# Latents that do not wait for cleared rows, and minima of a gated memory over one block

## The edit

The waits for the cleared rows move from the end of B to where `qC` and `kC` are first written, and a DMA that reads cleared rows takes the place of the two memsets. In ml, VectorE first forms, once for each direction, head and block, the least gate value of all blocks beyond it (`least_of`, `beyond`). A job's masked minimum then runs over its own 128 columns, starting from that value, and its exponential becomes two instructions: one straight from `a_row` for the other blocks, one for its own block.

```diff
@@ gpsimd_b
-            g.wait_ge(*after("cleared"))
@@ scalar_b, vector_b (the same line in each)
-            a.wait_ge(*after("cleared"))
@@ gpsimd_c
-            g.memset(qC[C_QK:, :, :], 0.0).then_inc(*GPSIMD.up())
-            g.memset(kC[C_QK:, :, :], 0.0).then_inc(*GPSIMD.up("C", "zero"))
+            g.wait_ge(*after("cleared"))
+            spare = P - C_QK
+            for dst in (qC, kC):
+                g.dma_start(dst[C_QK:, :, :].rearrange("p h t -> p (h t)"),
+                            x_dram[0:spare * C_HEADS * T // D, :].rearrange("(p r) d -> p (r d)", p=spare)).then_inc(
+                                *ZERO_IN.up("C", "zero"))
@@ scalar_c and vector_c, turned_heads (the same line in each)
+                a.wait_ge(*after("cleared"))
@@ scalar_ml, soft
-                t = att_ml.prob(i)[:, 0:att_ml.width(i)]
...
-                a.activation(t, t, ACT.Exp, bias=st_ml[:, n, w, 0, h:h + 1], scale=-1.0).then_inc(...)
+                if others:
+                    k0 = 0 if w == 0 else (n + 1) * P
+                    a.activation(t[:, others], a_row[:, w, h, k0:k0 + width - P], ACT.Exp, bias=bias,
+                                 scale=-1.0).then_inc(*SCALAR.up())
+                a.activation(t[:, own_block], t[:, own_block], ACT.Exp, bias=bias, scale=-1.0).then_inc(...)
@@ vector_ml
+            def least(v):
+                rows_of(1)(v)
+                for w in range(2):
+                    v.wait_ge(*after("ml", "a_row", w, 2))
+                    own(v, VECTOR).tensor_reduce(least_of[:, w], a_row[:, w].rearrange("p h (b t) -> p h b t", b=NB), AX_X,
+                                                 ALU.min).then_inc(*VECTOR.up())
+                    order = range(1, NB) if w == 0 else range(NB - 2, -1, -1)
+                    for n in order:
+                        far = n - 1 if w == 0 else n + 1
+                        ...   # beyond[n] = min(beyond[far], least_of[far]), 6 small instructions in all
-            vector_linear(v, "mq", empty, behind={0: sums, 1: rows_of(0), 2: rows_of(1)})
-            v.wait_ge(*after("ml", "a_row", 1, 2))
+            vector_linear(v, "mq", empty, behind={0: sums, 1: rows_of(0), 2: least})
...
-                mask = masks[:, 0, T - width:T] if w == 0 else masks[:, 1, 0:width]
-                own(v, VECTOR).tensor_tensor_reduce(t[:, 0:width], a_row[:, w, h, k0:k0 + width], mask, 1.0, 0.0, ALU.add,
+                mask = masks[:, 0, T - P:T] if w == 0 else masks[:, 1, 0:P]
+                own(v, VECTOR).tensor_tensor_reduce(t[:, own_block], a_row[:, w, h, n * P:(n + 1) * P], mask, 1.0,
+                                                    beyond[:, w, n, h:h + 1] if others else 0.0, ALU.add,
                                                     ALU.min, st_ml[:, n, w, 0, h:h + 1]).then_inc(*VECTOR.up("ml", "nm", i))
```

More of the change, by code:

```diff
@@ L267, in build @@
         NEAR_IN, T5_IN = ([landing(f"{n}{i}") for i in range(2)] for n in ("near", "t5_"))
-        WR_IN, CLEAR = landing("w_route"), landing("cleared")
+        WR_IN, CLEAR, ZERO_IN = landing("w_route"), landing("cleared"), landing("zero")
         SCATTER = [landing(f"scattered{i}") for i in range(8)]
@@ L1256, in vector_b @@
             meet(v, "B")
-            v.wait_ge(*after("cleared"))
         mem = region()
@@ L1453, in turned_heads @@
             def turned_heads(b):
+                v.wait_ge(*after("cleared"))
                 for side, dst in enumerate((qC, kC)):
@@ L2245, in build @@
         ex = mem.tile("ex", [P, 2, 2, M_HEADS])
+        least_of = mem.tile("least_of", [P, 2, M_HEADS, NB])
+        beyond = mem.tile("beyond", [P, 2, NB, M_HEADS])
         masks = Region(nc, hT_at, w_at).tile("masks", [P, 2, T])
@@ L2285, in tensor_ml, with own_and_others @@
             end("ml", "pe")
+        def own_and_others(w, width):
+            if w == 0:
+                return slice(width - P, width), slice(0, width - P) if width > P else None
+            return slice(0, P), slice(P, width) if width > P else None
         def scalar_ml(a):
@@ L2307, in soft @@
                 n, w, h = way_of[i]
-                t = att_ml.prob(i)[:, 0:att_ml.width(i)]
+                t, width = att_ml.prob(i), att_ml.width(i)
+                own_block, others = own_and_others(w, width)
+                bias = st_ml[:, n, w, 0, h:h + 1]
                 a.wait_ge(*after("ml", "nm", i))
-                a.activation(t, t, ACT.Exp, bias=st_ml[:, n, w, 0, h:h + 1], scale=-1.0).then_inc(*SCALAR.up("ml", "gated", i))
+                if others:
+                    k0 = 0 if w == 0 else (n + 1) * P
+                    a.activation(t[:, others], a_row[:, w, h, k0:k0 + width - P], ACT.Exp, bias=bias,
+                                 scale=-1.0).then_inc(*SCALAR.up())
+                a.activation(t[:, own_block], t[:, own_block], ACT.Exp, bias=bias, scale=-1.0).then_inc(*SCALAR.up("ml", "gated", i))
             def post(a, i):
@@ L2341, in rows_of @@
                 return rows
-            vector_linear(v, "mq", empty, behind={0: sums, 1: rows_of(0), 2: rows_of(1)})
-            v.wait_ge(*after("ml", "a_row", 1, 2))
+            def least(v):
[7 more added lines that the diff above has]
+                        far = n - 1 if w == 0 else n + 1
+                        if n == order[0]:
+                            own(v, VECTOR).tensor_scalar(beyond[:, w, n, :], least_of[:, w, :, far], 0.0, None,
+                                                         ALU.min).then_inc(*VECTOR.up())
+                        else:
+                            own(v, VECTOR).tensor_tensor(beyond[:, w, n, :], beyond[:, w, far, :], least_of[:, w, :, far],
+                                                         ALU.min).then_inc(*VECTOR.up())
+            vector_linear(v, "mq", empty, behind={0: sums, 1: rows_of(0), 2: least})
             v.wait_ge(*after("ml", "mask", 1))
@@ L2350, in soft @@
                     v.wait_ge(*after("ml", "t", i - len(att_ml.probs), 0))
-                k0 = 0 if w == 0 else n * P
-                mask = masks[:, 0, T - width:T] if w == 0 else masks[:, 1, 0:width]
-                own(v, VECTOR).tensor_tensor_reduce(t[:, 0:width], a_row[:, w, h, k0:k0 + width], mask, 1.0, 0.0, ALU.add,
+                own_block, others = own_and_others(w, width)
+                mask = masks[:, 0, T - P:T] if w == 0 else masks[:, 1, 0:P]
+                own(v, VECTOR).tensor_tensor_reduce(t[:, own_block], a_row[:, w, h, n * P:(n + 1) * P], mask, 1.0,
+                                                    beyond[:, w, n, h:h + 1] if others else 0.0, ALU.add,
                                                     ALU.min, st_ml[:, n, w, 0, h:h + 1]).then_inc(*VECTOR.up("ml", "nm", i))
```

## The computation

```python
# latent attention C
c_q, c_kv, k_rope = jnp.split(h_c, [Q_LORA, Q_LORA + KV_LORA], axis=-1)
q  = (rms_norm(c_q, q_norm_g) @ w_uq).reshape(Bsz, T, C_HEADS, C_NOPE + C_ROPE)
kv = (rms_norm(c_kv, kv_norm_g) @ w_ukv).reshape(Bsz, T, C_HEADS, C_NOPE + C_V)
...
# gated memory, for every chunk; the backward way is the same on flipped rows
log_d = jnp.where(tril, bcum[..., :, None] - bcum[..., None, :] + ic[..., None, :], -jnp.inf)
m_inter = bcum + m_st[..., None]
m_t = jnp.maximum(jnp.max(log_d, axis=-1), m_inter)
dmat = jnp.exp(log_d - m_t[..., None])
sc = jnp.einsum('bhtd,bhsd->bhts', qc, kc) * dmat
```

## The kernel as it stood

| what | value |
|---|---|
| median of 3 runs | 2522.74 us (2521.95 to 2526.63) |
| the profiled execution | 2522.87 us, its span 2521.1 us |
| busy over the span | PE 89%, PEld 72%, DVE 52%, ACT 43%, POOL 7% |
| chain that ended last, by engine | PE 54%, DVE 8%, ACT 4% |
| 275 to 290 us | PE busy 5.87, DVE 3.93, ACT 4.25, POOL 6.95 us; granted clock 0.84 |
| 290 to 310 us | PE busy 14.28, DVE 8.87, ACT 7.90, POOL 0 us; granted clock 0.69 |
| 310 to 326 us | PE busy 15.03, DVE 11.76, ACT 8.28 us; granted clock 1.00 |
| 1051 to 1115 us (ml) | PE busy 50.72, DVE 54.10, ACT 34.57, POOL 13.41 us; granted clock 0.92 |

### One profiled run, no edit

One profiled execution on the slowest core, in us unless ns is written; L12 is line 12 of the kernel. 1 busy time (PEld: TensorE's weight loads), 2 busy tenths in 40 slices (PEclk: granted clock), 3 DMA queues, 4 the chain that ended last, 5 costly groups with the idle time before them and its releaser, 6 DMA issues.

```text
span 2521.1 us, 29041 instructions
## 1 busy us (share of the span) xinstructions
PE 2253.5 (89%) x11240; PEld 1803.0 (72%) x11240; DVE 1316.9 (52%) x2235; ACT 1085.8 (43%) x1746; POOL 176.0 (7%) x171
## 2 busy tenths in 40 slices
PE   7899797499894799989899999999998898999999
PEld 4788666355451678778778887877877687788787
DVE  1325354578775463475555553345447555555533
ACT  2424262277664345354443332245447445433322
POOL 2100100211111010210000001012000000000100
PEclk8899899699997899999999999999999999999999
DMA  7327411699996211102223222231110122233221
GB/s 229 126 94 175 105 68 74 271 344 382 380 385 250 69 34 34 67 17 101 67 67 100 93 92 100 100 130 46 63 51 1 67 101 67 67 100 101 100 91 77
DMA packets 137919, 308.23 MB, mean 122 GB/s; under 512 B 16643, under 2 KB 84227, under 8 KB 124815
## 3 DMA queue, kind: packets, MB, share of 16 engines
q1 hardware_dynamic: 118384, 242.32, 26.9%
q0 software_dynamic: 19392, 63.98, 8.4%
HBM read 275.25 MB, written 38.33 MB: 124 GB/s over the span
## 4 chain that ended last, share of the span: by engine, by line
PE 54%; DVE 8%; ACT 4%; issue 2%; DMA 0%; POOL 0%; DVEq 0%; POOLq 0%; ACTq 0%
PE bank L349 15%; PE bank L350 15%; PE bank L351 15%; PE bank L345 6%; PE bank L789 2%; PE bank L558 1%; ACT w_hi L512 1%; DVE w_lo L422 1%; DVE w_lo L519 1%; DVE prob_df L857 0%; ACT w_hi L417 0%; DMA rows<-rows_out,dest 0%; DVE prob_ml L2361 0%; DVE r L2044 0%; DVE o_df L891 0%
## 5 line engine op out<-in xcount | busy, mean ns | idle before, releaser
L422 DVE TENSOR_TENSOR w_lo<-raw,w_hi 128x2048 fp32r<-128x2048 f32 (+1 forms) x107 | 247.3, 2312 | 393.9 <-ACT w_hi L417 393.9
L417 ACT CAST w_hi<-raw 128x2048 fp32r<-128x2048 f32 (+1 forms) x107 | 202.6, 1894 | 406.1 <-PE bank L351 406.1
L349 PE MATMUL bank<-hT_hi,w_hi 128*128 128x512 f32 x888 | 349.2, 393 | 0.0
L350 PE MATMUL bank<-hT_lo,w_hi 128*128 128x512 f32 x888 | 348.0, 392 | 0.0
L351 PE MATMUL bank<-hT_hi,w_lo 128*128 128x512 f32 x888 | 347.6, 391 | 0.0
L349 PE MATMUL bank<-w_hi,hT_hi 128*128 128x512 f32 (+4 forms) x832 | 302.2, 363 | 11.4 <-DVE hT_lo L576 3.9
L351 PE MATMUL bank<-w_hi,hT_lo 128*128 128x512 f32 (+4 forms) x832 | 300.8, 362 | 0.0
L350 PE MATMUL bank<-w_lo,hT_hi 128*128 128x512 f32 (+4 forms) x832 | 300.4, 361 | 0.0
L349 PEld LDWEIGHTS bank<-hT_hi,w_hi 128*128 128x128 f32 x888 | 168.5, 190 | 36.6 <-issue 1.7
L351 PEld LDWEIGHTS bank<-hT_hi,w_lo 128*128 128x128 f32 x888 | 168.3, 189 | 35.6
L350 PEld LDWEIGHTS bank<-hT_lo,w_hi 128*128 128x128 f32 x888 | 168.3, 190 | 34.5
(11 more groups left out here) (596 smaller groups left out, 3774.0 us busy)
## 6 DMA issues: line engine op xcount, KB each, us to landing
gate_up<-in_w_experts SPq DMA_DIRECT2D x64, 1024.0 KB, 25.9
raw<-in_ffn_w_up SPq DMA_DIRECT2D x88, 512.0 KB, 4.4
down<-in_w_experts SPq DMA_DIRECT2D x32, 1024.0 KB, 27.8
raw<-in_ffn_w_down SPq DMA_DIRECT2D x22, 1024.0 KB, 4.7
rows_in<-qB POOLq DMA_DIRECT2D x1, 12032.0 KB, 64.2
raw<-in_ev_w_in SPq DMA_DIRECT2D x10, 1024.0 KB, 4.9
xg<-rows_in POOLq DMA_DIRECT2D x32, 256.0 KB, 8.7
rows_out<-yo POOLq DMA_DIRECT2D x32, 256.0 KB, 6.6
```

What stands on the lines that cost most here:

```text
L349: pe.matmul(dst, w[0], m[0], start=start, stop=False)
L350: pe.matmul(dst, w[0], m[1], start=False, stop=False)
L417: a.copy(h.hi[:, 0:n], raws[i % N_RAW][:, 0:n]).then_inc(*SCALAR.up("w hi", i))
L422: v.tensor_tensor(h.lo[:, 0:n], raws[i % N_RAW][:, 0:n], h.hi[:, 0:n].bitcast(F32), ALU.subtract).then_inc(*VECTOR.up("w lo", i))
```

## A guess before measuring

Each place had its own bound: in C a wait idling TensorE 13.9 us, in ml largely TensorE's pace. Savings of 9.4 + 1.5 + 2 = 12.9 us, less half a microsecond, gave 2510.5 us, range 2505 to 2516.

## Timing with the edit

Run time stayed within half a per cent, down by 0.33%.

| | before | after |
|---|---|---|
| median | 2522.34 us (10 runs, 2518.68 to 2526.63) | 2514.05 us (10 runs, 2509.12 to 2517.38) |
| ratio | | 0.9967, 95% interval 0.9958 to 0.9975 |
| the profiled execution | 2522.87 us, span 2521.1 us | 2516.82 us, span 2515.0 us |

The kernel is 8.3 us faster; the interval is 6.3 to 10.6 us. The forecast was 2510.5 us, within 2505 to 2516.

The account below looks back on a forecast made before the run.

Parts of the forecast that it names:

- The drain behind the product: Start of C: without the wait three banks drain during the product, so the transposes start near 285.3 us, saving 9.4 us.
- the 1.5 us of the clock: C, 290 to 310 us: TensorE's clock, 0.69 of full after idling, may hold after a shorter pause, saving 1.5 us.
- the 2 us of ml: Stage ml: shorter minima cut TensorE's waits by 0.2 to 0.4 us each, against 24 second exponentials; net 2 us saved.
- the half microsecond allowed: Later stages: half a microsecond taken off the summed gain for what they give back.
- vanish inside this: Start of C: the 2.89 us of two tiny VectorE instructions beside GpSimd's memset disappear within the 9.4 us saved.
- The copy of zeros: C: the DMA of zeros starts at 282 us, over 25 us before the attention needs it, and costs nothing.
- The new reductions: Ahead of ml: about 6 us of reductions run while TensorE is still in mq's product, where VectorE idles.

## Review

### Why the prediction was right, and where its steps failed

The change made the kernel 8.3 us faster (2522.34 to 2514.05 us, interval 6.3 to 10.6). The main cause is the shorter gap on TensorE between C's product and the transposes of the latents: 13.9 us of idle time became 4.3. The transposes began 10.1 us earlier, 0.5 of it because the product itself ended earlier in that execution. It took the moved waits and the exchanged memsets together: with the waits moved and the memsets kept the gap was still 10.66 us. The change of C alone gave 6.8 us (4.3 to 9.3), that of ml alone nothing that could be measured (ratio 1.0005, 0.9993 to 1.0017).

The time lay inside the forecast range of 2505 to 2516 us, 3.5 us above the forecast itself. The gain had been put too high, at 12.2 us. The drain behind the product came out as worked out, the 1.5 us of the clock did not come, the 2 us of ml show in its stage but not in the total, and in the profiled pair later stages took back far more than the half microsecond allowed. That the time still fell inside the range is owed in part to the range's width.

**The drain behind the product.** The prediction had three of the product's four banks emptied while TensorE still worked, and only the last block left, 4.4 us from the product's end to the transposes: a start at 285.3 us and a gain of 9.4. They began at 284.7, after a gap of 4.31 us that is 9.6 us shorter than before. The sum of the path was right. One reading in it was not: the product did not give a bank every 4.5 us. The copies of the four banks began at 273.6, 276.0, 278.2 and 280.5 us, one every 2.3 us, which still left three of them done in time.

**What brought that gain.** This step failed, though it did not change the sum. The prediction gave all 9.4 us to the wait ("without that wait") and let the pause of two VectorE instructions beside GpSimd's memset "vanish inside this". It does not vanish with the wait. TensorE's idle time ahead of the transposes in the four combinations:

| | memsets | DMA of zeros |
|---|---|---|
| wait at the end of B | 13.87 us | 12.91 us |
| wait where `qC` is written | 10.66 us | 4.31 us |

In the trace with 12.91 us the rows happened to be cleared 1.1 us later than in the one with 13.87, so the exchange was worth more there than these two numbers say.

With only the waits moved it shrank by 3.2 us. The rows are still cleared only near 282 us, so the memsets start exactly when the last block's mean squares are turned into roots, and VectorE's steps of 0.24 and 0.17 us took 3.32 and 3.43 us, each until its memset ended. Exchanging the memsets for a DMA was worth 6.2 us on the start of the transposes once the waits were moved. With the waits kept it was worth 2.66 us, counted from the clearing to the transposes (12.50 against 9.84 us). In the whole kernel, the changed one with its memsets put back was 3.3 us faster than the kernel before (0.3 to 6.0), and with the DMA 8.3 and 12.6 us in two sets of runs. The Trainium skill's page "SBUF — State Buffer", section "Who interferes with whom", says that GpSimd and VectorE share one pair of SBUF ports as a lock, held for a whole instruction, and that `tensor_scalar` can take it. This trace agrees: a `tensor_scalar` on 128x2 waited for a memset of 3.5 us to end, while a copy from a bank beside the memset in the kernel before kept its 0.59 us.

**TensorE's clock.** The 1.5 us put on a clock that might hold after a shorter pause did not come. From the first transpose to the attention it took 32.1 us before and 32.5 after, as these two stretches show, before and then after (columns as above):

```profile
295.00:326.30 31.30, 29.05 (x124) 18.81 (x124) 17.11 (x53) 13.60 (x27) 0.00 (x0) 0.88 0.00 1
```

```profile
285.00:316.80 31.80, 29.53 (x125) 19.09 (x124) 17.13 (x53) 13.91 (x27) 0.05 (x1) 0.87 0.17 35
```

The first 6 us behind the pause, before and then after, and the rest from 9 us on, before and then after:

```profile
294.75:300.75 6.00, 5.02 (x15) 3.56 (x16) 0.90 (x2) 1.38 (x2) 0.00 (x0) 0.50 0.01 3
```

```profile
284.69:290.69 6.00, 5.02 (x15) 3.56 (x16) 0.90 (x2) 1.38 (x2) 0.36 (x1) 0.50 0.79 178
```

```profile
303.75:326.30 22.55, 21.28 (x104) 14.08 (x103) 14.67 (x45) 11.41 (x23) 0.00 (x0) 1.00 0.00 1
```

```profile
293.69:316.80 23.11, 21.82 (x106) 14.44 (x106) 14.69 (x45) 11.79 (x23) 0.00 (x0) 1.00 0.02 2
```

Here a pause of 4.3 us cost as much clock as one of 13.9: 0.50, which is 1.2 GHz, for 6 us, and later 1.00, which is 2.4 GHz. It does not always fall so early. With the change of C alone the same pause of 4.31 us was followed by a granted clock of 0.57 over the first 6 us: the twelve transposes took 2.05 us instead of 2.79, the matmuls behind them fell to 1.2 GHz, and 31.8 us passed up to the attention. The Trainium skill's page "TensorE: Matmul & The Clock Gate", section "Part 1: The HAM clock gate (the "warmup" mystery)", has the array at 1.2 GHz when it is idle or cold and at 2.4 when it has been busy; the 0.50 behind the pause and the 1.00 after further work agree with that.

**The copy of zeros.** Predicted to start at 282 us and to cost nothing. It was issued at 284.0 us, the DMA engines were idle again from 290.7 us on, and the attention began at 317.2, so nothing waited for it.

**ml.** The prediction took 6.3 us of work from VectorE's minima, of which TensorE would hide most, and counted 2 us net. The minima took 14.1 us instead of 19.1, so 5.0 us went: one that starts from a value per partition took 350 ns where one that starts from a constant took 291. The three traces with wide minima and one exponential took 65.3, 64.5 and 64.3 us from the first minimum to the last sum of squares, the four with the change 61.5, 62.3, 63.5 and 63.5: 2.0 us less in the mean. TensorE's wait ahead of the transposes of ml was 12.6, 10.9 and 10.7 us in the first three and 9.8, 9.8, 11.0 and 10.2 in the four, 1.2 us less in the mean, so the mechanism shows, but smaller than the profiled pair alone says. With the second exponential alone the stage took 66.2 us, 0.9 to 1.9 us longer, in one trace. The new reductions took 2.29 us each and ended before the last bank of mq, the product ahead of ml, was read. In the whole kernel the 2 us are not confirmed: the change of ml alone can be at most 1.8 us faster by its interval, while in the same set of runs the kernel with both changes was 3.5 us below the one with C's alone (2511.75 against 2515.28 us). What ml is worth in the total stays open.

**What later stages give back.** Half a microsecond was allowed. The profiled pair gave back 7.2: 4.0 us in the experts, in whose later part the DMA engines moved 381 GB/s instead of 385, and 3.2 us behind the cross attention, where 122 matmuls met a granted clock of 0.86 instead of 0.98. The first is not the change's doing as far as the traces show: over eight traces that stretch took 307.8 to 314.5 us, 309.2 with the change of C alone and 310.9 in the other trace of the changed kernel. The second stays open: 281.8 and 281.2 us in the two traces of the changed kernel, 278.2 to 279.0 in the six others, among them one with all of the change but the DMA of zeros. In both traces of the changed kernel the granted clock was 0.50 over 5 us there, from 20 us behind the first output of the cross attention, and in the others 0.88 to 1.00. No run isolated why. Even ahead of the change the executions differ: C's product ended between 278.1 and 280.9 us in the eight traces. Two sets of runs of the same kernel, 8.3 us faster (6.3 to 10.6) and 12.6 (8.3 to 16.6), show how far the total itself is known. The predicted 12.9 us less half a microsecond lie above the first interval and inside the second.

### What to carry to other kernels

When a wait is moved away, ask what its release used to start beside it: here two memsets began with the same release, and without exchanging them 6.2 of the 10 us at the transposes would have gone to two small VectorE steps that waited for them. Changes that touch the same chain don't simply add up: the exchange alone was worth 2.7 us and the moved waits alone 3.2 us, and both together shortened TensorE's idle time by 9.6. And a gain of a few microseconds on an engine that only half paces its stage is best judged by the length of the stage in several traces; in a kernel of 2.5 ms the total doesn't show it.

### What the runs showed of the hardware

While GpSimd ran a memset of 32x4096 float32 (3.5 us), a VectorE `tensor_scalar` of 2 to 4 columns from SBUF to SBUF did not end before the memset had ended, in three places: 2.89 and 3.32 us for a pair that takes 0.24, and 3.43 us for one that takes 0.17. A VectorE copy of 416 columns from a bank kept its 0.59 us beside the same memset.

In ml, the third minimum over 128 columns, with two SBUF inputs, took 1.09 or 1.10 us instead of 0.29 in all eight traces. It ran beside a `TENSOR_TENSOR` of 1.27 us by which GpSimd split weights, and ended 0.1 to 0.2 us after it. The two minima ahead of it, beside the ends of other GpSimd instructions, took 0.45 to 0.57 us.

A minimum that starts from a per-partition value took 350 ns instead of the 291 of one that starts from a constant.
